# A hybrid decoder step: the squares of x and their sums moved from ScalarE and VectorE to GpSimd

## The chip, the cores and the metric

The kernel is one launch on one core of a Trainium2 chip. The metric is the device time of that core in microseconds, as the median of several executions. The core has five instruction streams that run beside each other and meet only at semaphores: TensorE (PE in the profile) for matrix products, VectorE (DVE) and ScalarE (ACT) for elementwise work, GpSimd (POOL), and SyncE (SP), which here only starts transfers. Each engine executes its own stream strictly in order, so a wait at one instruction holds everything behind it on that engine.

## The reference, cut to what matters

The reference is one layer of a decoder for 256 prompt tokens and 64 sample tokens (8 sequences of 8), 320 columns in all, with a model width of 2048. What matters here is how it starts:

```
h = x * rsqrt(mean(x * x, axis=-1) + 1e-6) * g_attn      # RMSNorm
z = h @ w_in                                             # one combined projection, then split
# forget gates, gated linear attention (4 heads), forgetting attention (8 heads, paged cache)
merged = sigmoid(gate_a) * (o_gla @ w_pa) + sigmoid(gate_b) * (o_fox @ w_pb)
x = x + merged @ w_o
x = x + (silu(h2 @ w_gate) * (h2 @ w_up)) @ w_down       # h2 = RMSNorm(x)
y = RMSNorm(x)
```

Everything is float32. The mean of the squares of x is needed per token, but only as a factor on the projected values: the kernel multiplies the unnormalised `x * g_attn` with the weights and scales the product afterwards by `rstd_x`.

## The kernel before

**Layout.** Features lie on the 128 partitions: x is 16 tiles (`KT`) of 128 partitions x 320 tokens. It lands in 8 transfers of two tiles each (`x_landed_0` to `x_landed_7`), in `x_raw`, the first half of the buffer `gates`. Weights come as units of 8 tiles of 128x128 (512 KB), through four slots. A float32 product is made of three matmuls in the fp32r format: every operand is split into `high` (rounded) and `low` (the rest), and PE adds high x high, high x low and low x high (lines 1017 to 1019, and 1239 to 1241 in the first stage).

**Preparing a weight unit.** `prepare(u)` is in two streams: ACT copies `weights_raw` to `weights_high` (line 413), DVE subtracts it from the raw one into `weights_low` (line 614) and counts `low_ready`, for which PE waits. DVE's subtraction reads two buffers in SBUF.

**The first stage** is written out by hand on each engine, and it is where the change sits.

- ACT, for each pair c of x tiles: two scaled copies to `a_high` (line 539), then the squares of the whole pair, 128x640, into one of two buffers `squares_x` (line 543, counted by `x_squared`), and from pair 2 on after a wait for the sum that frees the buffer. Units 1, 2 and 3 are prepared behind pairs 0, 3 and 4.
- DVE, for each pair: two `a_low` tiles (line 904, with two inputs in SBUF, `x_raw` and `a_high`, counted by `x_low_ready`), then one add of squares to `sum_x`, 128x640 (line 909 for pair 1, line 912 for pairs 2 to 7, counted by `x_summed`). Units 1, 2 and 3 are prepared behind pairs 0, 3 and 4 here too, and units 4, 5 and 6 behind pair 7.
- PE, for each pair: 12 matmuls with two weight units (lines 1239 to 1241), each after the `a_low` tile that it needs. That makes 96 matmuls in 8 pairs. Then it goes on with unit 4 (the first use of `multiply`, line 1017). After the first tile of unit 4 stand the two matmuls with a matrix of ones that add `sum_x` over the partitions (through line 1030); they wait for `x_summed` (line 1035).
- From that sum DVE and ACT make `rstd_x` (lines 659 to 663 of the program, and 423 and 424), with which all later products are scaled.
- POOL makes constants from the start: `ones`, `ident`, the row `scan_fox`, then eight masks (lines 343 to 366), counted by `constants_ready`. DVE waits for these only before the scan at line 680, PE at line 1054. After `constants_ready` POOL waits until x has been read and squared (lines 369 and 370), since `scan_gla` lies in `x_raw`. Each POOL operation waits for the one before (`link`).

**After the first stage** PE runs 526 further units in one stream. ACT and DVE prepare each unit two units ahead and read the products in between. The numbers of the slots and of the waits don't depend on the squares.

Of the kernel before, what the change touches and what calls it, by code (L numbers as in the profile page):

```python
# [11 lines left out]
ALU = mybir.AluOpType  # L12
ACT = mybir.ActivationFunctionType
# [17 lines left out]
KT = D // P  # L31
# [43 lines left out]
x_back_0 x_back_1 x_back_2 x_back_3 states_landed keys_landed values_landed  # L75
state_prompt_stored state_sample_stored kv_stored_0 kv_stored_1 lf_stored y_stored
high_ready low_ready units_multiplied jobs_read vector_steps scalar_steps pool_steps
ones_ready ident_ready constants_ready scan_ready x_high_ready x_low_ready x_squared x_summed x_sum_spread x_mean_ready x_rstd_rough
z_row_ready e_row_ready lf_rows_ready ga1_ready a2_multiplied z_all_ready e_all_ready c_rows_ready c_turned bias_done causal_turned head_rows_ready bias_ready batch_rows_ready
to_end_ready decay_ready gla_turned gla_v_ready gla_attn_ready gla_states_done gla_intra_done gla_sample_done  # L80
gla_states_ready gla_states_s_ready gla_o_done gla_inter_done r_ready swish_exp_ready gla_squares gla_sum_ready
# [19 lines left out]
def hybrid_step(nc, xT, cache_kT, cache_v, cache_lf, state_gla, page_table, gains_in, w_gla_a2, w_narrow, w_project,  # L101
                w_merge, w_out, w_gate_up, w_down_a, w_down_b, yT, state_prompt, state_sample, kT, vT, lfT):
    with ExitStack() as ctx:
        def sb(name, shape, dt=F32):
            return ctx.enter_context(nc.sbuf_tensor(name, shape, dt))
# [8 lines left out]
        gates = sb("gates", [P, 2 * KT, T])  # L114
# [21 lines left out]
        x_raw = gates[:, 0:KT, :]  # L136
        decay_all = gates[:, 24:28, :]
        gla_v = gates[0:CH, 28:32, :].rearrange("p a b -> p (a b)").rearrange("p (c v) -> p c v", c=NC + 1)
        squares_x = gates[:, 16:20, :].rearrange("p (c a) b -> p c (a b)", c=2)
        sum_x = gates[:, 20:22, :].rearrange("p a b -> p (a b)")  # L140
        mean_x, tmp_x = gates[:, 16, :], gates[:, 17, :]
        z_all, e_all = gates[:, 16:20, :], gates[:, 20:24, :]
# [74 lines left out]
        def bank(b, a=0, n=512, rows=P):  # L217
            return psum[0:rows, b, a:a + n]
# [16 lines left out]
        on = {name: ctx.enter_context(nc.semaphore(name)) for name in SIGNALS}  # L235
# [91 lines left out]
        def _(pool):  # L327
            steps = [0]

            def link(instruction):  # L330
                steps[0] += 1
                instruction.then_inc(on["pool_steps"], 1)
                pool.wait_ge(on["pool_steps"], steps[0])
# [5 lines left out]
            link(pool.memset(scan_fox, 1.0))  # L339
            link(pool.memset(scan_fox[:, 0:1], 0.0))  # L340
            link(pool.memset(scan_fox[:, SEQ:T].rearrange("p (c t) -> p c t", t=NT)[:, :, 0:1], 0.0))
            pool.wait_ge(on["ones_ready"], 1)
            link(pool.affine_select(out=later, in_=ones[:, :], compare_op=ALU.is_gt, fill=0.0, base=0,
                                    pattern=[[-1, P]], channel_multiplier=1))
# [22 lines left out]
            pool.sem_inc(on["constants_ready"], 1)  # L367

            pool.wait_ge(on["x_low_ready"], KT)
            pool.wait_ge(on["x_squared"], KT // 2)  # L370
            link(pool.memset(scan_gla, 1.0))
            link(pool.memset(scan_gla[:, 0:SEQ].rearrange("p (c t) -> p c t", t=CH)[:, :, 0:1], 0.0))
            pool.memset(scan_gla[:, SEQ:T].rearrange("p (c t) -> p c t", t=NT)[:, :, 0:1], 0.0
# [24 lines left out]
        def _(act):  # L398
# [7 lines left out]
            def prepare(u):  # L406
                if u >= UNITS:
                    return
                act.wait_ge(landed[u % SLOTS], 16 * (u // SLOTS + 1))
                if u >= SLOTS:  # L410
                    act.wait_ge(on["units_multiplied"], u - SLOTS + 1)
                n = tiles_of(u) * P
                act.activation(high[:, u % SLOTS, 0:n], raw[:, u % SLOTS, 0:n], ACT.Copy).then_inc(on["high_ready"], 1)  # L413
# [122 lines left out]
            for c in range(8):  # L536
                act.wait_ge(on[f"x_landed_{c}"], 16)
                for k in (2 * c, 2 * c + 1):
                    act.activation(a_high[:, k, :], x_raw[:, k, :], ACT.Copy, scale=gains[:, G_ATTN + k:G_ATTN + k + 1]
                                   ).then_inc(on["x_high_ready"], 1)  # L540
                if c >= 2:
                    act.wait_ge(on["x_summed"], max(1, c - 2))
                act.activation(squares_x[:, c % 2, :], x_raw[:, 2 * c:2 * c + 2, :].rearrange("p a b -> p (a b)"), ACT.Square
                               ).then_inc(on["x_squared"], 1)
                if c in (0, 3, 4):
                    prepare(1 + (0, 3, 4).index(c))

# [25 lines left out]
            for c in range(CHUNKS):  # L573
                final = c == CHUNKS - 1
                for s in range(U_CHUNK):
# [10 lines left out]
                    if 4 <= s <= 4 * CT and s % 4 == 0:  # L586
                        f = s // 4 - 1
# [13 lines left out]
        def _(dve):  # L601
            steps = [0]

            def link(instruction):
                steps[0] += 1
                instruction.then_inc(on["vector_steps"], 1)
                dve.wait_ge(on["vector_steps"], steps[0])

            def prepare(u):
                if u >= UNITS:  # L610
                    return
                dve.wait_ge(on["high_ready"], u + 1)
                n = tiles_of(u) * P
                dve.tensor_tensor(low[:, u % SLOTS, 0:n], raw[:, u % SLOTS, 0:n], high[:, u % SLOTS, 0:n].bitcast(F32),  # L614
                                  ALU.subtract).then_inc(on["low_ready"], 1)
# [285 lines left out]
            for c in range(8):  # L901
                for k in (2 * c, 2 * c + 1):
                    dve.wait_ge(on["x_high_ready"], k + 1)
                    dve.scalar_tensor_tensor(out=a_low[:, k, :], in0=x_raw[:, k, :], scalar=gains[:, G_ATTN + k:G_ATTN + k + 1],  # L904
                                             in1=a_high[:, k, :].bitcast(F32), op0=ALU.mult, op1=ALU.subtract
                                             ).then_inc(on["x_low_ready"], 1)
                dve.wait_ge(on["x_squared"], c + 1)
                if c == 1:
                    link(dve.tensor_tensor(sum_x, squares_x[:, 0, :], squares_x[:, 1, :], ALU.add))
                    dve.sem_inc(on["x_summed"], 1)  # L910
                if c > 1:
                    link(dve.tensor_tensor(sum_x, sum_x, squares_x[:, c % 2, :], ALU.add))
                    dve.sem_inc(on["x_summed"], 1)
                if c in (0, 3, 4):
                    prepare(1 + (0, 3, 4).index(c))

# [38 lines left out]
            for c in range(CHUNKS):  # L955
                final = c == CHUNKS - 1
                for s in range(U_CHUNK):
# [14 lines left out]
                    if s < 4 * CT and s % 4 == 2:  # L972
                        f = s // 4
# [4 lines left out]
                    if 4 <= s <= 4 * CT and s % 4 == 0:  # L978
                        f = s // 4 - 1
# [27 lines left out]
        def _(pe):  # L1007
# [18 lines left out]
            def turn(out, in_, rows, at=0):  # L1026
                return pe.transpose(out, in_, ident[at:at + rows, at:at + rows])  # L1027

            def add(out, lhsT, rhs, start=False, stop=False):
                return pe.matmul(out, lhsT, rhs, start=start, stop=stop, skip_group_check=True)  # L1030

            def first_turn(s, n):
                if s == 2 and n == 0:
                    pe.wait_ge(on["ones_ready"], 1)
                    pe.wait_ge(on["x_summed"], 7)
                    add(bank(7, 0, T), ones[:, :], sum_x[:, 0:T], start=True)
                    add(bank(7, 0, T), ones[:, :], sum_x[:, T:2 * T], stop=True).then_inc(on["x_sum_spread"], 1)
                if s == 4 and n < GH:
                    h = n
                    if h == 0:  # L1040
                        pe.wait_ge(on["a2_landed"], 16)
                        pe.wait_ge(on["ga1_ready"], 1)
                    pe.matmul(bank(2 + h, 0, T), w_a2[:, h * DK:(h + 1) * DK], ga1, start=True, stop=True
                              ).then_inc(on["a2_multiplied"], 1)
                if s == 6 and n == 0:
                    pe.wait_ge(on["ident_ready"], 1)
                    pe.wait_ge(on["c_rows_ready"], 1)
                    for k in range(2):
                        turn(bank(2, FH * k, FH), c_rows[:, k * P:(k + 1) * P], FH, 64)
                    for a in range(2):  # L1050
                        last = turn(bank(2, FH * (2 + a), FH), c_four[:, a, :], FH, 64)
                    last.then_inc(on["c_turned"], 1)
                if s == 6 and n == 2:
                    pe.wait_ge(on["constants_ready"], 1)
                    for a in range(2):
                        last = turn(bank(5, SAMPLE * a, SAMPLE), causal_four[:, a, :], SAMPLE)
                    last.then_inc(on["causal_turned"], 1)
                    minus = minus_head[64:64 + FH, :]
                    add(bank(6, 0, SAMPLE, SAMPLE), minus, c_rows[:, SEQ:T], start=True)
                    add(bank(6, SAMPLE, SEQ, SAMPLE), minus, c_rows[:, 0:SEQ], stop=True).then_inc(on["bias_done"], 1)  # L1060
                if s == 8 and n == 2:
                    pe.wait_ge(on["lf_past_landed"], 16 * NB * PAGES)
                    add(bank(7, 0, P, SAMPLE), lf_past[:, 0, :], later, start=True)
                    add(bank(7, 0, P, SAMPLE), lf_past[:, 1, :], ones[:, :])
                    add(bank(7, P, P, SAMPLE), lf_past[:, 1, :], later, stop=True).then_inc(on["bias_done"], 1)
# [326 lines left out]
```

## Time and profile before

| what | us |
|---|---|
| median of 3 runs | 1906.95 (1905.32 to 1907.64) |
| the profiled execution | 1908.32 |
| its span | 1906.5 |
| PE busy | 1880.9 (99%) |
| DVE busy | 973.2 (51%) |
| ACT busy | 688.9 (36%) |
| POOL busy | 17.1 (1%), 47 instructions |

The span is the time from the first to the last instruction in the trace; the 1.8 us that are missing to the execution's own time lie around it. "Busy" is the share in which an engine executes; an idle engine that nobody waits for costs nothing. PE is busy almost throughout, so what lengthens or shortens the kernel is time in which PE waits, or in which it runs at its lower clock. PE's row in 40 slices of 47.7 us begins with a 7 and then shows only 9s until the last slice, so nearly all of its waiting is at the start.

### The profile page before, as it was taken

How to read it: one execution, taken by the hardware profiler on the slowest of the kernel's cores; microseconds unless marked ns; L12 is line 12 of the kernel's file. 1: busy time of each engine (PE TensorE's matmuls, PEld its weight loads, DVE VectorE, ACT ScalarE, POOL GpSimd, SP SyncE). 2: the span in 40 equal slices, each digit the busy share in tenths (PEclk: the TensorE clock that was granted, in tenths of full speed). 3: DMA queues.
4: the chain of work that ended last, by engine and by line, in shares of the span. 5: the costliest groups of instructions: out<-in, count | busy, mean ns of one | idle time of the engine just before them, and what ended most of it. 6: DMA issues, size and time to landing. Idle time of an engine off the chain costs nothing.

```text
span 1906.5 us, 31235 instructions
## 1 busy us (share of the span) xinstructions
PE 1880.9 (99%) x13022; PEld 1832.7 (96%) x13022; DVE 973.2 (51%) x1348; ACT 688.9 (36%) x928; POOL 17.1 (1%) x47
## 2 busy tenths in 40 slices
PE   7999999999999999999999999999999999999996
PEld 7899989998999999999999999999999999999996
DVE  7474446445544644565554444444444444444454
ACT  5333323332332335334443333333333333333343
POOL 1000000000000000000000000000000000000000
PEclk9999999999999999999999999999999999999998
DMA  6365427444643554455444445454454444544453
GB/s 228 110 192 172 160 94 229 155 156 140 202 156 122 183 174 144 140 187 169 147 146 152 152 129 163 154 155 143 132 176 148 155 132 141 171 155 147 132 145 108
DMA packets 129343, 295.27 MB, mean 155 GB/s; under 512 B 15770, under 2 KB 59298, under 8 KB 129202
## 3 DMA queue, kind: packets, MB, share of 16 engines
q1 hardware_dynamic: 121666, 284.54, 47.7%
q10 hardware_dynamic: 7504, 8.72, 1.3%
q8 instruction: 103, 1.69, 0.4%
q14 instruction: 38, 0.31, 0.0%
q0 software_dynamic: 32, 0.01, 0.0%
HBM read 283.25 MB, written 9.97 MB: 154 GB/s over the span
## 4 chain that ended last, share of the span: by engine, by line
PE 95%; DVE 2%; issue 1%; ACT 1%; DMA 0%; DVEq 0%; SPq 0%
PE banks L1017 30%; PE banks L1018 29%; PE banks L1019 29%; PE banks L1030 3%; PE banks L1027 1%; ACT weights_high L413 1%; PE banks L1085 1%; PE banks L1117 1%; PE banks L1093 0%; DVE a_low L904 0%; DVE weights_low L614 0%; DVE gates L854 0%; DMA weights_raw<-in_w_project 0%; DVE gates L856 0%; PE banks L1074 0%
## 5 line engine op out<-in xcount | busy, mean ns | idle before, releaser
L614 DVE TENSOR_TENSOR weights_low<-weights_raw,weights_high 128x1024 fp32r<-128x1024 f32 (+2 forms) x530 | 607.2, 1146 | 575.6 <-ACT weights_high L413 571.9
L413 ACT ACTIVATE weights_high<-weights_raw 128x1024 fp32r<-128x1024 f32 (+2 forms) x530 | 525.1, 992 | 655.8 <-PE banks L1019 650.4
L1017 PE MATMUL banks<-a_high,weights_high 128*128 128x320 f32 x2224 | 715.9, 322 | 0.4 <-DVE weights_low L614 0.4
L1019 PE MATMUL banks<-a_high,weights_low 128*128 128x320 f32 x2224 | 688.1, 309 | 0.0
L1018 PE MATMUL banks<-a_low,weights_high 128*128 128x320 f32 x2224 | 688.0, 309 | 0.0
L1017 PE MATMUL banks<-b_high,weights_high 128*128 128x320 f32 x1664 | 514.9, 309 | 0.5 <-DVEq L855 0.4
L1018 PE MATMUL banks<-b_low,weights_high 128*128 128x320 f32 x1664 | 514.2, 309 | 0.0
L1019 PE MATMUL banks<-b_high,weights_low 128*128 128x320 f32 x1664 | 514.2, 309 | 0.0
L1017 PEld LDWEIGHTS banks<-a_high,weights_high 128*128 128x128 f32 x2224 | 418.7, 188 | 20.6 <-issue 14.9
L1018 PEld LDWEIGHTS banks<-a_low,weights_high 128*128 128x128 f32 x2224 | 419.2, 189 | 0.6
L1019 PEld LDWEIGHTS banks<-a_high,weights_low 128*128 128x128 f32 x2224 | 418.4, 188 | 0.0
L1017 PEld LDWEIGHTS banks<-b_high,weights_high 128*128 128x128 f32 x1664 | 312.3, 188 | 1.7 <-DVEq L855 1.5
L1018 PEld LDWEIGHTS banks<-b_low,weights_high 128*128 128x128 f32 x1664 | 312.3, 188 | 0.1
L1019 PEld LDWEIGHTS banks<-b_high,weights_low 128*128 128x128 f32 x1664 | 312.3, 188 | 0.0
L589 ACT ACTIVATE a_high<-area 128x320 fp32r<-128x320 f32 x44 | 20.8, 473 | 158.8 <-DVEq L985 158.8
L585 ACT ACTIVATE area<-area 128x320 f32<-128x320 f32 x44 | 20.8, 472 | 135.5 <-DVEq L977 135.5
L981 DVE TENSOR_TENSOR area<-banks,area 128x320 f32<-128x320 f32 x44 | 21.6, 492 | 50.7 <-PE banks L1019 50.7
L653 DVE TENSOR_TENSOR gates<-banks,rstd_x 128x320 f32<-128x320 f32 x32 | 15.7, 492 | 61.8 <-PE banks L1019 61.8
L1030 PE MATMUL banks<-area 128*32 128x128 f32 (+5 forms) x516 | 47.1, 265 | 0.0
L975 DVE TENSOR_TENSOR area<-banks,area 128x320 f32<-128x320 f32 x44 | 21.6, 492 | 49.8 <-PE banks L1019 49.8
L1030 PEld LDWEIGHTS banks<-area 128*32 128x32 f32 (+3 forms) x516 | 43.7, 149 | 3.2 <-issue 3.2
L888 DVE TENSOR_TENSOR gates<-banks,gates 128x320 f32<-128x320 f32 x64 | 31.4, 491 | 20.4 <-PE banks L1019 20.4
(209 smaller groups left out, 738.0 us busy)
## 6 DMA issues: line engine op xcount, KB each, us to landing
weights_raw<-in_w_gate_up SPq DMA_DIRECT2D x176, 512.0 KB, 3.4
weights_raw<-in_w_project SPq DMA_DIRECT2D x160, 512.0 KB, 3.5
weights_raw<-in_w_down_a SPq DMA_DIRECT2D x64, 384.0 KB, 3.1
weights_raw<-in_w_down_b SPq DMA_DIRECT2D x64, 320.0 KB, 2.9
weights_raw<-in_w_merge SPq DMA_DIRECT2D x32, 512.0 KB, 3.3
weights_raw<-in_w_out SPq DMA_DIRECT2D x32, 512.0 KB, 3.6
area<-in_cache_kT SPq DMA_DIRECT2D x128, 64.0 KB, 2.5
area<-in_cache_v SPq DMA_DIRECT2D x128, 64.0 KB, 2.9
```

The lines of the kernel that those rows point to most:

```text
L413: act.activation(high[:, u % SLOTS, 0:n], raw[:, u % SLOTS, 0:n], ACT.Copy).then_inc(on["high_ready"], 1)
L585: act.activation(silu_g, gate_s, ACT.Silu).then_inc(on["silu_ready"], 1)
L589: act.activation(a_high[:, f, :], hidden, ACT.Copy).then_inc(on["hidden_high_ready"], 1)
L614: dve.tensor_tensor(low[:, u % SLOTS, 0:n], raw[:, u % SLOTS, 0:n], high[:, u % SLOTS, 0:n].bitcast(F32), ALU.subtract).then_inc(on["low_r ...
L888: link(dve.tensor_tensor(a, bank((J_FFN + J_CHUNK * c + 2 * CT + m) % 2, 0, T), a, ALU.add))
L975: link(dve.tensor_tensor(gate_s, bank((J_FFN + J_CHUNK * c + 2 * f) % 2, 0, T), rstd, ALU.mult))
L981: link(dve.tensor_tensor(up_s, bank((J_FFN + J_CHUNK * c + 2 * f + 1) % 2, 0, T), rstd, ALU.mult))
L1017: pe.matmul(bank(b, 0, T), w_high, x_high[:, k, :], start=first and n == 0, stop=False, skip_group_check=True)
L1018: pe.matmul(bank(b, 0, T), w_high, x_low[:, k, :], start=False, stop=False, skip_group_check=True)
L1019: done = pe.matmul(bank(b, 0, T), w_low, x_high[:, k, :], start=False, stop=last and n == tiles - 1, skip_group_check=True)
L1027: return pe.transpose(out, in_, ident[at:at + rows, at:at + rows])
L1030: return pe.matmul(out, lhsT, rhs, start=start, stop=stop, skip_group_check=True)
```

## The change

GpSimd makes the squares and the sums. As soon as pair c of x has landed it multiplies the pair with itself, 128x640 (for pair 0 straight into `sum_x`, for the others into one buffer `squares_x`), and adds the result to `sum_x`: 8 multiplications and 7 additions, each after the one before. The `Square` of ACT and the add of DVE are gone, with their waits. The eight masks, which POOL made at the start, come behind the 15 operations. `x_summed` is counted once, after the last. The wait for `x_squared` at line 370 is gone.

```diff
@@ POOL, behind scan_fox and ahead of the masks @@
+            for c in range(8):
+                pool.wait_ge(on[f"x_landed_{c}"], 16)
+                x_pair = x_raw[:, 2 * c:2 * c + 2, :].rearrange("p a b -> p (a b)")
+                if c == 0:
+                    link(pool.tensor_tensor(sum_x, x_pair, x_pair, ALU.mult))
+                else:
+                    link(pool.tensor_tensor(squares_x, x_pair, x_pair, ALU.mult))
+                    link(pool.tensor_tensor(sum_x, sum_x, squares_x, ALU.add))
+            pool.sem_inc(on["x_summed"], 1)
@@ POOL, behind the masks @@
             pool.wait_ge(on["x_low_ready"], KT)
-            pool.wait_ge(on["x_squared"], KT // 2)
@@ ACT, per pair @@
-                if c >= 2:
-                    act.wait_ge(on["x_summed"], max(1, c - 2))
-                act.activation(squares_x[:, c % 2, :], x_raw[:, 2 * c:2 * c + 2, :].rearrange("p a b -> p (a b)"), ACT.Square
-                               ).then_inc(on["x_squared"], 1)
@@ DVE, per pair @@
-                dve.wait_ge(on["x_squared"], c + 1)
-                if c == 1:
-                    link(dve.tensor_tensor(sum_x, squares_x[:, 0, :], squares_x[:, 1, :], ALU.add))
-                    dve.sem_inc(on["x_summed"], 1)
-                if c > 1:
-                    link(dve.tensor_tensor(sum_x, sum_x, squares_x[:, c % 2, :], ALU.add))
-                    dve.sem_inc(on["x_summed"], 1)
@@ PE, unit 4, ahead of the matmuls with ones @@
-                    pe.wait_ge(on["x_summed"], 7)
+                    pe.wait_ge(on["x_summed"], 1)
```

How the instructions stand in the program, not in time. DVE's first stage before, from the first weight unit (`weights_low`) to the read of the sum (`gates<-banks`); `a_low` are the low parts of x, `gates<-gates` the adds of squares:

```order
L614 TENSOR_TENSOR weights_low<-weights_raw,weights_high 128x1024
L904 SCALAR_TENSOR_TENSOR a_low<-gates,gains,a_high 128x320 x2
L614 TENSOR_TENSOR weights_low<-weights_raw,weights_high 128x1024
L904 SCALAR_TENSOR_TENSOR a_low<-gates,gains,a_high 128x320 x2
L909 TENSOR_TENSOR gates<-gates 128x640
L904 SCALAR_TENSOR_TENSOR a_low<-gates,gains,a_high 128x320 x2
L912 TENSOR_TENSOR gates<-gates 128x640
L904 SCALAR_TENSOR_TENSOR a_low<-gates,gains,a_high 128x320 x2
L912 TENSOR_TENSOR gates<-gates 128x640
L614 TENSOR_TENSOR weights_low<-weights_raw,weights_high 128x1024
```

The same place after, on to the three units behind pair 7 (line numbers are those of the changed kernel):

```order
L618 TENSOR_TENSOR weights_low<-weights_raw,weights_high 128x1024
L908 SCALAR_TENSOR_TENSOR a_low<-gates,gains,a_high 128x320 x2
L618 TENSOR_TENSOR weights_low<-weights_raw,weights_high 128x1024
L908 SCALAR_TENSOR_TENSOR a_low<-gates,gains,a_high 128x320 x6
L618 TENSOR_TENSOR weights_low<-weights_raw,weights_high 128x1024
L908 SCALAR_TENSOR_TENSOR a_low<-gates,gains,a_high 128x320 x2
L618 TENSOR_TENSOR weights_low<-weights_raw,weights_high 128x1024
L908 SCALAR_TENSOR_TENSOR a_low<-gates,gains,a_high 128x320 x6
L618 TENSOR_TENSOR weights_low<-weights_raw,weights_high 128x1024 x3
L663 TENSOR_SCALAR gates<-banks 128x320
```

The seven adds are gone; the order of all else on DVE is the same. POOL's stream from `ident` on before (`area` and `keep_gla` are masks and scan rows):

```order
L337 AFFINE_SELECT ident<-ident 128x128
L339 MEMSET area 8x320
L340 MEMSET area 8x1
L341 MEMSET area 8x8
L343 AFFINE_SELECT area<-ones 128x128
L345 MEMSET keep_gla 64x128
L346 AFFINE_SELECT keep_gla<-keep_gla 64x128
```

And after, at the same place (`gates<-gates` are the squares, L346 and L348, and the sums, L349; ten more such rows follow before the mask `area<-ones`):

```order
L337 AFFINE_SELECT ident<-ident 128x128
L339 MEMSET area 8x320
L340 MEMSET area 8x1
L341 MEMSET area 8x8
L346 TENSOR_TENSOR gates<-gates 128x640
L348 TENSOR_TENSOR gates<-gates 128x640
L349 TENSOR_TENSOR gates<-gates 128x640
L348 TENSOR_TENSOR gates<-gates 128x640
L349 TENSOR_TENSOR gates<-gates 128x640
```

Fifteen operations of 128x640 now stand between the scan row and the masks; the masks follow in the order that they had.

## Rows read from the trace of the kernel before

**Rows 1.** The chain that ended last, 24 to 30 us (start, length, what).

```profile
25.52 0.74 DVE gates L912
...
26.40 1.24 DVE weights_low L614
...
27.68 0.41 PE banks L1017
```

**Rows 2.** Who waited for whom, PE, whole run (us in total, times, longest).

```profile
PE banks L1239 <- DVE a_low L904: 8.1, 1, 8.1
PE banks L1239 <- DVE weights_low L614: 1.2, 2, 1.0
...
PE banks L1017 <- DVE weights_low L614: 0.4, 1, 0.4
```

**Rows 3.** Timeline of PE, the first stage (start, length, engine, line, operation).

```profile
15.43 0.47 PE L1240 MATMUL banks<-a_low,weights_high 128*128 128x320 f32 x1
15.70 0.47 PE L1241 MATMUL banks<-a_high,weights_low 128*128 128x320 f32 x1
...
26.82 0.31 PE L1240 MATMUL banks<-a_low,weights_high 128*128 128x320 f32 x1
26.97 0.31 PE L1241 MATMUL banks<-a_high,weights_low 128*128 128x320 f32 x1
```

**Rows 4.** Timelines of ACT and DVE, the first stage and DVE's scan.

```profile
6.42 1.01 ACT L539 ACTIVATE a_high<-gates,gains 128x320 fp32r<-128x320 f32 x2 [0.31 <-DMA gates<-in_xT]
...
6.22 1.22 DVE L614 TENSOR_TENSOR weights_low<-weights_raw,weights_high 128x1024 fp32r<-128x1024 f32 x1 [4.92 <-ACT weights_high L413]
7.36 1.01 DVE L904 SCALAR_TENSOR_TENSOR a_low<-gates,gains,a_high 128x320 fp32r<-128x320 f32 x2
9.71 1.23 DVE L614 TENSOR_TENSOR weights_low<-weights_raw,weights_high 128x1024 fp32r<-128x1024 f32 x1 [1.34 <-ACT weights_high L413]
10.86 1.01 DVE L904 SCALAR_TENSOR_TENSOR a_low<-gates,gains,a_high 128x320 fp32r<-128x320 f32 x2
11.78 0.82 DVE L909 TENSOR_TENSOR gates<-gates 128x640 f32<-128x640 f32 x1
12.75 1.01 DVE L904 SCALAR_TENSOR_TENSOR a_low<-gates,gains,a_high 128x320 fp32r<-128x320 f32 x2
...
43.34 0.81 DVE L680 TENSOR_TENSOR_SCAN aux<-area,gates 8x320 f32<-8x320 f32 x1
```

**Rows 5.** Timeline of POOL, its masks.

```profile
2.37 0.29 POOL L343 TENSOR_SCALAR_AFFINE_SELECT area<-ones 128x128 f32<-128x128 f32 x1
...
6.37 2.10 POOL L364 TENSOR_SCALAR_AFFINE_SELECT area<-area 64x64 f32<-64x64 f32 x3
8.53 0.39 POOL L366 COPY area<-area 64x256 f32<-64x256 f32 x1
```

**Rows 6.** Line 364 alone, up to 6.5 us (duration in ns, min/median/max).

```profile
L364 POOL TENSOR_SCALAR_AFFINE_SELECT area<-area x1: 1221/1221/1221, 6.4 to 6.4; 64x64 f32<-64x64 f32 x1
```

**Rows 7.** Timelines of POOL and DVE around 125 us.

```profile
125.19 1.37 POOL L387 CAST batch_rows<-ident 64x256 fp32r<-64x256 f32 x2 [79.10 <-PE banks L1030]
...
123.93 1.23 DVE L614 TENSOR_TENSOR weights_low<-weights_raw,weights_high 128x1024 fp32r<-128x1024 f32 x1
...
125.48 0.81 DVE L795 TENSOR_TENSOR b_low<-area,b_high 128x640 fp32r<-128x640 f32 x1
126.21 1.42 DVE L614 TENSOR_TENSOR weights_low<-weights_raw,weights_high 128x1024 fp32r<-128x1024 f32 x1
```

**Rows 8.** Groups of POOL by line and shape (count, busy us, mean ns of one).

```profile
L371 POOL MEMSET gates<- 128x320 f32 x1 | 0.4, 366 | 16.7 <-DVE a_low L904 16.7
...
L336 POOL MEMSET ident<- 128x128 f32 x1 | 0.2, 206 | 0.0
```

**Rows 9.** Busy time in stretches of 5 us (PE, PEld, DVE, ACT, POOL, PEclk, DMA, GB/s).

```profile
40.00:45.00 5.00, 5.00 (x16) 3.81 (x17) 3.08 (x6) 1.89 (x3) 1.39 (x3) 0.51 0.33 110
45.00:50.00 5.00, 5.00 (x30) 5.00 (x29) 2.90 (x5) 1.91 (x4) 1.09 (x1) 0.80 0.35 108
```

More of the change, by code:

```diff
@@ L77 @@
 high_ready low_ready units_multiplied jobs_read vector_steps scalar_steps pool_steps
-ones_ready ident_ready constants_ready scan_ready x_high_ready x_low_ready x_squared x_summed x_sum_spread x_mean_ready x_rstd_rough
+ones_ready ident_ready constants_ready scan_ready x_high_ready x_low_ready x_summed x_sum_spread x_mean_ready x_rstd_rough
 z_row_ready e_row_ready lf_rows_ready ga1_ready a2_multiplied z_all_ready e_all_ready c_rows_ready c_turned bias_done causal_turned head_rows_ready bias_ready batch_rows_ready
@@ L138, in hybrid_step @@
         gla_v = gates[0:CH, 28:32, :].rearrange("p a b -> p (a b)").rearrange("p (c v) -> p c v", c=NC + 1)
-        squares_x = gates[:, 16:20, :].rearrange("p (c a) b -> p c (a b)", c=2)
+        squares_x = gates[:, 16:18, :].rearrange("p a b -> p (a b)")
         sum_x = gates[:, 20:22, :].rearrange("p a b -> p (a b)")
```

## The prediction

> **What bounds the kernel now.** I read the page first: PE is busy for 99% of the span, so only time in which PE waits or runs at its lower clock can be won or lost. Then the waits of PE: the first stage has 8.1 us for the first `a_low` tile, 1.2 for weight units and 0.4 at unit 4, 9.7 together [rows 2]. The chain that ended last shows whose pace that stage follows: up to 27.64 us it is DVE, the add and then `weights_low`, and PE starts unit 4 at 27.68, 0.04 us after DVE has the low part of that unit [rows 1]. Ahead of these stand `a_low` and add in turn, hardly with a gap [rows 4].
>
> But PE is nearly a bound of its own there. Its last first-stage matmul starts at 26.97 and the array can take the next 0.15 us later [rows 3], so PE waited only 27.68 - 27.12 = 0.56 us for unit 4. The reason is its clock: until about 16 us matmuls start 0.27 us apart, from then on 0.15 us apart [rows 3]. The first spacing is that of a stretch with a granted clock of 0.51, 1.2 GHz (16 matmuls in 5 us there, against 30 in the next 5, which are partly at full rate) [rows 9]. So a DVE without its adds can bring unit 4 forward by those 0.5 us, the time for which PE now waits, and hardly more.
>
> **The change part by part.**
>
> *DVE loses 7 adds.* From the start of one (11.78) to the start of the next `a_low` (12.75) are 0.97 us [rows 4]; seven times about 0.96 are 6.7 us off DVE's stretch up to 27.64.
>
> *ACT loses 8 squares.* DVE sets the pace, and ACT gets further ahead; I cost this at nothing. Unit 1 is no earlier, since its raw weights land no earlier.
>
> *POOL gains 15 operations of 128x640, before the masks.* The trace has no POOL operation with two inputs. The nearest rows: a memset of 320 elements a partition takes 366 ns and of 128 elements 206 ns, which makes 0.83 ns an element; which leaves 0.1 us fixed [rows 8]; the copy of 256 elements takes 0.39 us [rows 5], of which one pass at that rate is 0.21 and 0.18 is fixed. With one pass over 640 elements an operation costs 0.18 + 0.53 = 0.71 us, with two passes, one for each input, 0.18 + 1.07 = 1.25, and with the whole copy scaled by 2.5 and doubled 1.96. I take two passes: 1.25 us, of which 1.07 is the pass itself.
>
> *Contention of POOL and DVE.* Here lies the forecast. In the first stage POOL's affine select of 64x64 took 1.22 us, where the other two of its group took (2.10 - 1.22) with their gap, about 0.3 each [rows 5, 6]. It started at 6.37, while DVE's `weights_low` ran from 6.22 to 7.44 [rows 4], and it ended at 7.59, right after it. At 125 us it is the same on both sides. Two casts take 1.37 us, of which the second starts during DVE's two-input subtraction (125.48, 0.81) and is held until that ends; DVE's next operation, at 126.21, then takes 1.42 where the same one at 123.93 took 1.23 [rows 7]. The 0.19 us are one pass over the cast's 256 elements (0.21). So a DVE operation with two inputs in SBUF and a POOL operation that reads SBUF exclude each other; neither is slowed in proportion, the later one waits; and when both queue they take turns. All of DVE's work up to low part 6 is of that kind: `a_low` reads `x_raw` and `a_high`, `weights_low` the raw and the high weights.
>
> The Trainium skill, "SBUF — State Buffer", section "Who interferes with whom", says that a DVE instruction with two SBUF inputs and a GpSimd instruction that reads SBUF share a read interface, and the second to issue blocks until the first is done. By that rule, the trace agrees (1.22 us against 0.3). The same skill's "GPSIMD Engine Reference", section 3.1, gives 4497 ns for a two-input add of 2048 elements, so by its rate an estimate of 1.41 us for 640; with it the passes below would be 1.23 us instead of 1.07 and the sum 2.4 us higher. No run here shows that figure yet.
>
> *The sum.* Once x lands, POOL has always an operation ready, and between the end of DVE's unit 0 (7.44) and `a_low` of pair 7 DVE has 19 operations (16 `a_low`, 3 units). Taking turns, all 15 POOL operations fall in between, so their passes add to DVE's time; POOL's fixed part lies beside the DVE operation. The end of low part 4 is then: 27.64, less 6.7 for the adds, less the 1.3 us for which DVE was idle before unit 1 (POOL's passes now fill it) [rows 4], plus 15 x 1.07 = 16.05, which is 35.7 us. The last `a_low` is one unit spacing (1.15 us, from 6.22 to 7.36 without the wait) earlier, at 34.5; its pair's 12 matmuls at 0.147 end at 36.3, so PE starts unit 4 at 36.3 where it was 27.7: 8.6 us later. POOL's sums are done at about 32, so the matmuls with ones don't wait. If PE is at 1.2 GHz for those 12, it costs 12 x 0.12 = 1.4 more, and a further spell like that of 40 to 50 us would cost 5 x 0.49 + 5 x 0.20 = 3.4 [rows 9]. The clock's term is between 0 and 4.8. I take 1.4: DVE gives PE a pair of tiles every 2 x (0.46 + 1.07) = 3.1 us (two `a_low` take 0.92, from 10.86 to 11.78 [rows 4]), and the 12 matmuls of a pair take 1.8 us at full rate and 3.2 at half, so PE has gaps if it is fast and none if it is slow. Behind unit 4 PE is the bound, and nothing gives the delay back: 8.6 + 1.4 = 10.0 us. The profiled execution's 1908.3 becomes 1918.3; it lies 1.4 above the median, so the forecast for the median is 1906.95 + 10.0 = 1917.
>
> *The masks* come at 32 us plus POOL's 5.6 us for them (2.37 to 8.92 before, less the 0.9 in which it was held) [rows 5], about 38. DVE's scan needs them at 43.3 before [rows 4] and about 53 now; they are hidden by 15 us, and if that cover were gone the price would be what is missing of it. `scan_gla` waits for the last `a_low` as before and moves with it. SP's queue issues what it issued, in the same order; its weight loads wait for `low_ready` and slide with it, as does the time at which they are needed. Cost nothing.
>
> **The rivals.**
>
> *Short passes.* Turns as above, but one pass of 0.53 us: 15 x 0.53 = 8.0 us, which is what the adds and the idle time give back (6.7 + 1.3). With PE's tail of 0.6: +0.6 us, 1907.5. For it: only one-input rates are measured. Against it: two inputs need two reads if the engine reads one at a time.
>
> *No contention that counts.* Then DVE is done with pair 7 by 25.5 - 6 x 0.96 = 19.8 us [rows 1], PE works on without a gap, and ends its 96 matmuls at about 26.7. POOL starts at 6.4 and needs 15 x (1.25 + 0.1 for the semaphore) = 20.3, done at 26.7: PE goes through, -0.5 us, 1906.5. If an operation takes 1.96, POOL is done at 37 and PE stands at unit 4: +9. So even here little is to be won, and much to be lost above 1.4 us an operation. Against it: three places in the trace [rows 5 to 7].
>
> *DVE always goes first.* If POOL gets through only when DVE has nothing queued, DVE runs ahead up to low part 6 at 27.6 - 6.7 + 2 x 1.15 = 23.2, and POOL's 15 operations, one of which fits into DVE's idle time, come after: 23 + 14 x 1.35 = 42. PE then stands at unit 4 from 27 to 42, and its matmuls after that start at 1.2 GHz: +14 + 1.4, 1922. For it: DVE's queue is always full. Against it: the cast got in between two DVE operations that followed each other closely [rows 7].
>
> *The other side: faster.* No contention, and the spell at the lower clock from 40 to 50 us doesn't come: it costs 3.4 us [rows 9], and it would be gone if PE came to that point with a longer run at full rate. -0.5 - 3.4 = -3.9 us, 1903. It decides only if POOL is done before 27.3. Against it: nothing in the change touches the instructions around that point.
>
> **How the numbers follow.** A measurement of this kernel tells a difference of about 0.2%, 3.8 us. Chances: the forecast's turns with long passes 0.62 (all slower), DVE first 0.08 (slower), short passes 0.11 (same), no contention 0.16 (0.11 same, 0.05 slower through a long POOL), the other side 0.03 (faster). So faster 0.03, same 0.22, slower 0.75. The range: upwards the pass by the bound of 1.96 - 0.18 would give +20, which I leave out mostly; a pass of 1.4 us with a clock term of 1.4 gives 1922, and this is also DVE first. Downwards a pass of 0.75 gives 1909 with no clock term, and I go to 1908 to take in part of the two cases that end near no change. Range 1908 to 1923.
>
> **What would show it.** In the profile of the changed kernel: POOL's 15 operations with durations well above 1.3 us, 1.5 to 2.3 when held; DVE's `a_low` with means well above 0.55 us, near 1.5; POOL done with the sums at 30 to 35 us; PE waiting for `a_low` and `weights_low` for 10 us or more beyond the 9.7 of now, in eight portions; unit 4 at 34 to 38 us; everything behind shifted by a constant. The matmuls with ones wait for nothing. I am wrong if `a_low` stays at 0.55 us; if it does and PE waits at the ones, it was POOL's own time.

## The result and the profile after

| | before | after |
|---|---|---|
| median of 6 runs each, us | 1906.61 | 1917.41 (1916.16 to 1918.36) |
| the profiled execution, us | 1908.32 | 1917.24 |
| its span, us | 1906.5 | 1915.5 |

The ratio is 1.0057, with a 95% interval of 1.0046 to 1.0068: slower by about 10.8 us (8.8 to 13.0 by the interval). The forecast was 1917.

The timeline of POOL in the changed kernel (start, length, engine, line, operation; from there in brackets the idle time before and its releaser) shows the 15 operations; the first five and the last stand here. Those of lines 346 and 348 are squares, those of line 349 sums:

```profile
6.19 2.22 POOL L346 TENSOR_TENSOR gates<-gates 128x640 f32<-128x640 f32 x1 [3.90 <-DMA gates<-in_xT]
9.55 1.25 POOL L348 TENSOR_TENSOR gates<-gates 128x640 f32<-128x640 f32 x1 [1.14 <-DMA gates<-in_xT]
10.88 2.42 POOL L349 TENSOR_TENSOR gates<-gates 128x640 f32<-128x640 f32 x1
13.37 1.39 POOL L348 TENSOR_TENSOR gates<-gates 128x640 f32<-128x640 f32 x1
14.84 1.69 POOL L349 TENSOR_TENSOR gates<-gates 128x640 f32<-128x640 f32 x1
...
32.42 1.67 POOL L349 TENSOR_TENSOR gates<-gates 128x640 f32<-128x640 f32 x1
```

A sum takes 1.67 us or more and most squares 1.38. One is different: the second began while DVE was idle, and took 1.25 us. The first began 0.1 us after DVE's `weights_low` (6.07 to 7.30) and took 2.22, so the engine that comes second waits. DVE's timeline over the same time, which answers to [rows 4]:

```profile
6.07 1.23 DVE L618 TENSOR_TENSOR weights_low<-weights_raw,weights_high 128x1024 fp32r<-128x1024 f32 x1 [4.77 <-ACT weights_high L421]
7.21 2.00 DVE L908 SCALAR_TENSOR_TENSOR a_low<-gates,gains,a_high 128x320 fp32r<-128x320 f32 x2
9.73 2.16 DVE L618 TENSOR_TENSOR weights_low<-weights_raw,weights_high 128x1024 fp32r<-128x1024 f32 x1 [0.51 <-ACT weights_high L421]
11.81 9.77 DVE L908 SCALAR_TENSOR_TENSOR a_low<-gates,gains,a_high 128x320 fp32r<-128x320 f32 x6
21.50 2.59 DVE L618 TENSOR_TENSOR weights_low<-weights_raw,weights_high 128x1024 fp32r<-128x1024 f32 x1
24.01 3.29 DVE L908 SCALAR_TENSOR_TENSOR a_low<-gates,gains,a_high 128x320 fp32r<-128x320 f32 x2
27.22 2.27 DVE L618 TENSOR_TENSOR weights_low<-weights_raw,weights_high 128x1024 fp32r<-128x1024 f32 x1
29.41 6.49 DVE L908 SCALAR_TENSOR_TENSOR a_low<-gates,gains,a_high 128x320 fp32r<-128x320 f32 x6
35.82 2.42 DVE L618 TENSOR_TENSOR weights_low<-weights_raw,weights_high 128x1024 fp32r<-128x1024 f32 x2
```

Six `a_low` take 9.77 us in a row where two took 1.01 before. Line 908 alone, in a stretch with two of them (min/median/max in ns), gives both prices: 1844 with a sum in between, 1537 with a square. Free, it is 545 (e2 below).

```profile
L908 DVE SCALAR_TENSOR_TENSOR a_low<-gates,gains,a_high x2: 1537/1690/1844, 11.8 to 13.6; 128x320 fp32r<-128x320 f32 x2
```

So a square takes 0.99 us from DVE and a sum 1.30. Twelve of the 16 `a_low` and all three `weights_low` between them are held once each, which makes 15, as many as POOL has operations. The last three `a_low`, after POOL's last sum, are free again. PE pays. Its waits, which answer to [rows 2], and its way into unit 4:

```profile
PE banks L1236 <- DVE a_low L908: 13.3, 7, 8.9
PE banks L1236 <- DVE weights_low L618: 2.1, 2, 1.1
```

```profile
22.75 0.31 PE L1237 MATMUL banks<-a_low,weights_high 128*128 128x320 f32 x1
22.90 0.31 PE L1238 MATMUL banks<-a_high,weights_low 128*128 128x320 f32 x1
25.69 0.60 PE L1236 MATMUL banks<-a_high,weights_high 128*128 128x320 f32 x1 [2.48 <-DVE a_low L908]
26.09 0.47 PE L1237 MATMUL banks<-a_low,weights_high 128*128 128x320 f32 x1
26.36 0.47 PE L1238 MATMUL banks<-a_high,weights_low 128*128 128x320 f32 x1
...
38.74 0.31 PE L1014 MATMUL banks<-a_high,weights_high 128*128 128x320 f32 x1
...
39.18 1.24 PE L1027 MATMUL banks<-gates,ones 128*128 128x320 f32 x4
```

Unit 4 starts at 38.74 instead of 27.68, 11.06 us later, and the matmuls with ones (line 1027) wait for nothing. Before the 2.48 us of idle time PE's matmuls start 0.15 us apart, behind it 0.27 us. The stretches of 5 us (PE, PEld, DVE, ACT, POOL, PEclk, DMA, GB/s) show the lower clock there, 0.50, and the spell of [rows 9] again:

```profile
20.00:25.00 5.00, 2.25 (x12) 1.76 (x12) 5.00 (x4) 2.00 (x2) 4.84 (x3) 0.99 0.10 39
25.00:30.00 5.00, 2.76 (x8) 1.99 (x9) 5.00 (x4) 0.00 (x0) 4.76 (x4) 0.50 0.31 105
30.00:35.00 5.00, 4.77 (x17) 4.12 (x17) 5.00 (x5) 0.00 (x0) 4.54 (x6) 0.50 0.92 301
...
50.00:55.00 5.00, 5.00 (x19) 3.81 (x18) 3.67 (x8) 2.36 (x4) 1.31 (x3) 0.72 0.44 124
55.00:60.00 5.00, 5.00 (x35) 4.79 (x34) 2.98 (x5) 1.83 (x4) 1.16 (x1) 0.94 0.35 110
```

In this execution the spell costs 5 x 0.28 + 5 x 0.06 = 1.7 us in place of 3.4. So of the 11.06 us some 9.3 remain, and the span is longer by 9.0.

### The profile page after: what moved, and what is told of

It reads as the page before. It is cut to its first block, busy times and chain, and to the rows that moved or that the text cites. A ratio compares the mean times of both kernels' runs of the same rounds, so it can differ in the third digit from the quotient of the medians.

```text
span 1915.5 us, 31234 instructions
## 1 busy us (share of the span) xinstructions
PE 1884.4 (98%) x13022; PEld 1834.4 (96%) x13022; DVE 984.8 (51%) x1341; ACT 683.3 (36%) x920; POOL 44.8 (2%) x62
## 3 DMA queue, kind: packets, MB, share of 16 engines
q8 instruction: 103, 1.69, 0.4%
## 4 chain that ended last, share of the span: by engine, by line
PE 97%; DVE 2%; DMA 0%; ACT 0%; DVEq 0%; SPq 0%; issue 0%
PE banks L1014 31%; PE banks L1015 30%; PE banks L1016 30%; PE banks L1027 3%; PE banks L1024 1%; DVE a_low L908 1%; PE banks L1082 1%; PE banks L1114 1%; PE banks L1090 0%; DVE weights_low L618 0%; DMA weights_raw<-in_w_project 0%; PE banks L1071 0%; DVE gates L1001 0%; PE banks L1040 0%; PE banks L1236 0%; PE banks L1120 0%
## 5 line engine op out<-in xcount | busy, mean ns | idle before, releaser
L1014 PEld LDWEIGHTS banks<-a_high,weights_high 128*128 128x128 f32 x2224 | 418.5, 188 | 19.6 <-issue 14.5
```

What stands on the lines that cost most here:

```text
L1014: pe.matmul(bank(b, 0, T), w_high, x_high[:, k, :], start=first and n == 0, stop=False, skip_group_check=True)
```

## The experiments

The theory: a DVE operation with two inputs in SBUF and a POOL operation that reads SBUF exclude each other for the time of the pass over the elements, and take turns. The experiments start from the changed kernel; only e3 is written as an edit of the kernel before. Each is compared with runs of the kernel before that stood beside it, 1906.40 us for e1 to e4 and 1907.48 for e5 to e7. Where squares are left out or replaced (e1, e2, e5, e7), the outputs are not those of the reference. "Unit 4" below is 0.44 us before the matmuls with ones where PE doesn't wait for the sum.

### e1: no squares

```diff
-            for c in range(8): ...        # the 15 operations
+            link(pool.memset(sum_x, 8.0))
```

> The changed kernel with the 15 GpSimd operations left out: one memset gives sum_x a constant, so the squares of x are made nowhere and the outputs have a norm factor of 1 in the first RMSNorm. It shows the most that freeing VectorE and ScalarE of this work can bring. Theory (VectorE and GpSimd take turns at reading SBUF): a_low stays at 0.55 us, the last one ends near 20 us, and TensorE is the bound of the first stage: unit 4 at about 26.8 us in place of 27.7, so 1905.5 to 1906.5, under 0.1% below the kernel before. Rival (the loss comes from something other than the 15 operations, such as the masks' place): unit 4 stays near 38 us and the time at 1917.

Measured: 1904.68 us against 1906.40, ratio 0.9992 (0.9982 to 1.0001): a little below what was expected, and not clear of no change. `a_low` had a median of 544 ns, and the last began at 19.0. Unit 4 came at 24.4, 2.4 us before what was expected. The timeline of PE shows why:

```profile
11.70 0.47 PE L1231 MATMUL banks<-a_high,weights_low 128*128 128x320 f32 x1
11.97 0.43 PE L1229 MATMUL banks<-a_high,weights_high 128*128 128x320 f32 x1
12.23 0.32 PE L1230 MATMUL banks<-a_low,weights_high 128*128 128x320 f32 x1
12.38 0.31 PE L1231 MATMUL banks<-a_high,weights_low 128*128 128x320 f32 x1
```

The spacing goes from 0.27 to 0.15 at 12 us, not at 16 as in [rows 3]. Between the first six matmuls and the rest PE waited 0.36 us instead of 1.0, and the rest began at 10.2 instead of 11.0. From there to the end of the 96 it took 14.2 us instead of 16.1, most of it because it reached the short spacing sooner. With the 0.56 us of PE's wait at unit 4 this makes 0.8 + 1.9 + 0.56 = 3.3 us. So a kernel in which this work costs nothing gains at most 0.2% by the interval, and without the 15 operations the whole loss is gone.

### e2: as busy, but writing only

```diff
-                    link(pool.tensor_tensor(...))    # each of the 15
+                    link(pool.memset(gates[:, 16:20, :], 1.0))    # 128x1280, then a constant in sum_x
```

> The changed kernel with each of the 15 two-input operations replaced by a memset of 128x1280, which only writes and by the memset rows should take about 1.17 us; then a constant in sum_x. The squares are left out. GpSimd is as busy over the first stage as in the changed kernel, but reads nothing. Theory (only reads exclude each other): a_low stays at 0.55 us, GpSimd is done at about 26 us, unit 4 at about 27, time as without the squares, 1905.5 to 1907.5. Rival (any busy GpSimd, its writes or its traffic, slows VectorE): a_low well above 0.55 us, unit 4 at 33 us or later, 1912 or more.

Measured: 1905.88 us, ratio 0.9996 (0.9986 to 1.0005). POOL and `a_low` (ns, min/median/max) in this kernel:

```profile
14.60 1.17 POOL L346 MEMSET gates<- 128x1280 f32 x1
```

```profile
L906 DVE SCALAR_TENSOR_TENSOR a_low<-gates,gains,a_high x16: 545/547/551, 7.2 to 18.9; 128x320 fp32r<-128x320 f32 x16
```

Fifteen operations of 1.17 us, one behind the other, and not one `a_low` took more than 551 ns. A busy POOL as such, its writes and its semaphores are out; it is the reading. Unit 4 began at 24.3, as in e1 and not at 27, and then PE waited 1.57 us at the matmuls with ones, for POOL's last memset.

### e3: ScalarE squares, GpSimd only sums

```diff
+            for c in range(1, 8):                  # POOL, ahead of the masks; ACT stays as in the kernel before
+                pool.wait_ge(on["x_squared"], c + 1)
+                link(pool.tensor_tensor(sum_x, sum_x if c > 1 else squares_x[:, 0, :], squares_x[:, c % 2, :], ALU.add))
+                pool.sem_inc(on["x_summed"], 1)
-                ...                                # DVE: the seven adds and their wait for x_squared
```

> ScalarE squares as in the kernel before, GpSimd makes only the 7 sums, VectorE none: 7 operations in place of 15. Theory (each GpSimd operation takes 1.17 us from VectorE): low part of unit 4 ends at 19.6 + 7 x 1.17 = 27.8 us, unit 4 starts at 28 to 28.5, time within 1 us of the kernel before, 1906.5 to 1908; a_low mean near 1.0 us. Rival (a loss that doesn't depend on the number of operations, as GpSimd in the stage at all): 1912 or more. Rival (GpSimd's own time decides): sums done before 27 us, no effect on a_low, 1906.

Measured: 1910.63 us, ratio 1.0025 (1.0014 to 1.0035). This lies between the expectations, and none of them has it: 4.2 us of loss with 7 operations, where 15 lose 10.8. The low part of unit 4 was due at 27.8 and came at 30.2, and unit 4 itself at 33.3. Three terms explain these 2.4 us. A sum costs 1.30 us, not 1.17, which is 0.9 over seven. DVE stood idle for 0.5 us at 14 us. And the 19.6 us of the expectation left out DVE's idle time before unit 1, as if POOL filled it; here POOL's first sum began only at 11.3, and DVE stood idle before unit 1 for 1.55 us:

```profile
9.62 1.23 DVE L618 TENSOR_TENSOR weights_low<-weights_raw,weights_high 128x1024 fp32r<-128x1024 f32 x1 [1.55 <-ACT weights_high L417]
11.28 1.90 POOL L344 TENSOR_TENSOR gates<-gates 128x640 f32<-128x640 f32 x1 [8.99 <-ACT gates L547]
```

The three make 2.95 us; 0.3 come back because DVE began 0.3 us sooner, and 0.2 because the seven sums together took 8.9 us and not 9.1. Then the clock:

```profile
20.00:25.00 5.00, 1.85 (x6) 1.21 (x6) 5.00 (x4) 5.00 (x9) 4.39 (x4) 0.74 0.43 147
25.00:30.00 5.00, 4.98 (x20) 4.72 (x21) 5.00 (x7) 0.45 (x1) 4.44 (x8) 0.57 0.82 264
```

PE had little to do from 20 to 25 us, its clock fell, and when DVE was ready, PE was behind: 3.1 us from the low part of unit 4 to its first matmul. The theory has the direction, but the lower clock adds to what DVE loses. In this trace the spell of [rows 9] is missing, the granted clock is 1.00 from 40 to 50 us; so of the 5.6 us at unit 4 only 2.1 are left in the span.

### e4: the masks first again

```diff
+            (the eight masks, as in the kernel before)
             for c in range(8): ...        # the 15 operations
-            (the eight masks)
```

> The changed kernel with the masks back in front of the squares. Theory: the 15 operations still fall between VectorE's operations, only from 8.9 us on, so the first pair of a_low is not held; the sums end at about 37 us, unit 4 starts at 37 to 40 us, time 1915 to 1919. Rival (the masks' new place costs a good part of the loss, by holding VectorE at 34 to 43 us or by coming late): 1912 or less.

Measured: 1916.27 us, ratio 1.0049 (1.0032 to 1.0066). The sums ended at 34.9, two microseconds before what I expected, and unit 4 came at 38.5, as expected; the new place of the masks costs nothing that can be seen. They themselves are held where they stand in the changed kernel: the two selects of `keep_gla` in its line 358 take 1.58 us there, and the same two 0.63 here.

### e5: half the elements, the same number of turns

```diff
-                    link(pool.tensor_tensor(squares_x, x_pair, x_pair, ALU.mult))
-                    link(pool.tensor_tensor(sum_x, sum_x, squares_x, ALU.add))
+                    link(pool.tensor_tensor(squares_x[:, 0:T], x_raw[:, 2 * c, :], x_raw[:, 2 * c, :], ALU.mult))
+                    link(pool.tensor_tensor(sum_x[:, 0:T], sum_x[:, 0:T], squares_x[:, 0:T], ALU.add))
```

> The changed kernel with GpSimd's 15 operations, but 14 of them on one tile of 320 in place of a pair of 640, so half of the squares are left out. Same number of turns, half the elements. Theory (what is taken from VectorE is the pass over the elements; with the passes measured in the changed kernel, 0.99 us for a square and 1.30 for a sum, 0.5 and 0.65 here): a_low about 1.05 us behind a square and 1.2 behind a sum, all passes together 8.5 us, low part of unit 4 at 28 us, unit 4 at 28.5 to 31 with TensorE's lower clock, time 1906.5 to 1910. Rival (a fixed price per operation, for the turn itself): a_low stays near 1.5 us and the time at 1914 or more.

Measured: 1909.78 us, ratio 1.0011 (1.0001 to 1.0020), within the expected range. `a_low` took 1003 ns with a square in between and 1154 with a sum, so 0.46 and 0.61 above its 545. The low part of unit 4 was ready at 28.0, as expected, and unit 4 came at 29.9. From half to full width the price rises by 0.53 us for a square and 0.69 for a sum: 1.66 and 2.16 ns an element, and almost nothing is left as a price of the turn. Six `a_low` in a row, 6.10 us here, 9.77 in the changed kernel:

```profile
11.33 6.10 DVE L907 SCALAR_TENSOR_TENSOR a_low<-gates,gains,a_high 128x320 fp32r<-128x320 f32 x6
```

### e6: all of it after the last a_low

```diff
+            pool.wait_ge(on["x_low_ready"], KT)
             for c in range(8): ...        # the 15 operations
```

> The changed kernel with all 15 operations held back until the last a_low is done, so that nothing of them falls between VectorE's a_low tiles. It gives GpSimd's own time and the price if VectorE always went first. Theory: a_low stays at 0.55 us, the last ends near 19.5 us, TensorE ends its 96 matmuls near 25 and does the first tile of unit 4, then waits at the matmuls with ones until GpSimd has the sums: 19.5 + 15 operations of 1.25 to 1.6 us = 40 to 43 us, 12 to 15 us behind the kernel before, and then starts at 1.2 GHz: 1919 to 1924. Rival (GpSimd alone is much quicker, and only the taking of turns made it slow, below 0.9 us an operation): sums at 33 us or before, 1912 or less.

Measured: 1923.44 us, ratio 1.0093 (1.0076 to 1.0109). POOL, once DVE was done, and PE's wait:

```profile
36.60 1.53 POOL L350 TENSOR_TENSOR gates<-gates 128x640 f32<-128x640 f32 x1
38.21 1.25 POOL L349 TENSOR_TENSOR gates<-gates 128x640 f32<-128x640 f32 x1
```

```profile
44.21 2.47 PE L1028 MATMUL banks<-gates,ones 128*128 128x320 f32 x4 [18.37 <-POOLq L351]
```

Undisturbed a square takes 1.25 us and a sum 1.53. The sums were done at 44.0, and PE stood for 18.4 us. So an order in which DVE always goes first would have cost more than the changed kernel does: e6 is 6.0 us slower, and it starts POOL later by only an operation or two. These prices also give an estimate for a POOL that disturbs nobody: POOL could begin its second square at about 8.5 us (as in e2), and 7 squares and 7 sums with 0.08 us between them end at 29.1. In the kernel before the matmuls with ones start at 28.22:

```profile
28.22 1.24 PE L1030 MATMUL banks<-gates,ones 128*128 128x320 f32 x4
```

So by this estimate GpSimd would bring nothing here even without any contention.

### e7: addition and multiplication exchanged

```diff
-                    link(pool.tensor_tensor(squares_x, x_pair, x_pair, ALU.mult))
-                    link(pool.tensor_tensor(sum_x, sum_x, squares_x, ALU.add))
+                    link(pool.tensor_tensor(squares_x, x_pair, x_pair, ALU.add))
+                    link(pool.tensor_tensor(sum_x, squares_x, x_pair, ALU.mult))
```

> In the changed kernel a square held VectorE for 0.99 us and a sum for 1.30. Here the operation with twice the same operand is an addition (x + x) and the one with two different operands a multiplication ((x + x) * x), so the values are not the squares' sums over all of x. If the operands decide (reading two buffers costs more than one buffer twice): the first stays at 1.38 us and the second at 1.69. If the operation decides (an addition costs more than a multiplication): the first takes 1.69 and the second 1.38. Time near the changed kernel's either way, 1914 to 1920.

Measured: 1917.16 us in one execution. Lines 348 and 349 of it (ns, min/median/max), held by DVE for the most part:

```profile
L348 POOL TENSOR_TENSOR gates<-gates x7: 1252/1380/2116, 9.2 to 30.6; 128x640 f32<-128x640 f32 x7
L349 POOL TENSOR_TENSOR gates<-gates x7: 1672/1688/2415, 10.5 to 32.0; 128x640 f32<-128x640 f32 x7
```

The addition now takes 1.38 and the multiplication 1.69, where in the changed kernel the multiplication takes 1.38 and the addition 1.70: the operands decide, not the operation. An operation with the same buffer twice is 0.3 us cheaper over 640 elements than one with two buffers.

## Why the prediction was right, point by point

- **DVE sets the pace, PE is close behind.** Right as to the changed kernel. But the most that could be won was put at 0.56 us, and e1 gained 3.3 us at unit 4, more than half of it because PE went over from the long spacing (0.27 us between starts) to the short one (0.15) 4 us sooner; the median gained 1.7. The step took the time at the long spacing as given. For the sum of the changed kernel it played no part.
- **Cost of a POOL operation.** 1.25 us by two passes; measured 1.25 for the square and 1.53 for the sum. The estimate of 1.41 us from the rate in the Trainium skill's "GPSIMD Engine Reference", section 3.1, is for an add of two inputs, and the sum here took 1.53.
- **Exclusion and turns.** Right, and shown: DVE's tiles are held by reading operations (changed kernel, e3 to e5, e7) and not by writing ones (e2). That they take turns shows in the count: 15 reading operations, and 15 of DVE's operations held once each. What was not varied is DVE's side. One place in the kernel before bears on it: at 125 us a cast of POOL and a DVE operation with one input in SBUF and one in PSUM (`banks`) ran together, and both took their free time, 0.40 and 0.48 us.

```profile
125.08 0.48 DVE L648 SCALAR_TENSOR_TENSOR fox_qkv<-banks,rstd_x 128x320 f32<-128x320 f32 x1
L387 POOL CAST batch_rows<-ident x1: 396/396/396, 125.2 to 125.2; 64x256 fp32r<-64x256 f32 x1
```

- **What the passes add up to.** Put at 15 x 1.07 = 16.05 us; measured 8 x 0.99 + 7 x 1.30 = 17.0. With it the low part of unit 4 comes out at 36.7; it was ready at 37.1, where 35.7 was forecast. The rest is DVE's idle time before unit 1: the sum took all 1.3 us of it as filled, and 0.51 were left, in which DVE waited for ACT's copy of unit 1.
- **PE's tail and the clock.** From the low part of unit 4 to its start were put 0.6 us, and 1.4 for the clock, 2.0 together; measured 1.7 in the changed kernel, and 3.1 in e3. The size is about right, but the way is another. The prediction had the last 12 matmuls at the long spacing and no gaps for a slow PE. In fact PE's last 24 matmuls ran 0.15 us apart; it was late because some two dozen before them, from 25.69 to 35.05, had run at 0.27, and because DVE's last three `a_low` came quickly again once POOL's sums were done.
- **The sign that failed.** PE was to wait 10 us or more beyond the 9.7 of before, in eight portions. It waited 13.3 + 2.1 = 15.4 us, 5.7 more. Much of the rest of the delay is in matmuls at the long spacing, not in waits. Unit 4 came at 38.7, just outside the 34 to 38 that were given.
- **The sum.** 8.6 + 1.4 = 10.0 us forecast; the profiled spans differ by 9.0, the medians by 10.8. That it fits so well is partly luck: unit 4 came 11.06 us later and not 10.0, and in the profiled execution the later spell at the lower clock, which the forecast left unchanged, was 1.7 us shorter. How long this spell is seems to be a matter of the execution rather than of the kernel: it cost 3.4 us in the traces of e1, e4 and e5, 1.7 in e2 and e7 and nothing in e3, and 24 executions of the kernel before lie between 1904.2 us at a mean granted clock of 0.997 and 1908.8 us at 0.995. So single profiled executions can't be compared to better than some 3 us.
- **The lower end of the range.** A pass of 0.75 us without a clock term gives 8.6 - 15 x 0.32 = 3.8 us, so about 1911, not the 1909 that is written; nothing hangs on it.
- **Masks, ACT, SP at nothing.** Right for the masks (e4), though they were held too and ended at 42.8 us, not at 38; DVE's scan began at 53.4. ACT had a small share, the 0.51 us above. For SP it was only argued: it doesn't show as a releaser of PE's waits.
- **The rivals.** Short passes fall by e5's slope of 1.66 and 2.16 ns an element, twice the 0.83 ns of one pass or more. No contention falls by `a_low`. "DVE first" was priced at 1922, and e6, which comes near it, measured 1923.4; but it isn't what happens. "The other side" rested on no contention, which fell; its other half, that the spell can be gone, is seen in e3's trace.

## What to carry to other kernels

Work moved from VectorE to GpSimd is not off VectorE if both read SBUF: each GpSimd operation took 0.99 to 1.30 us from VectorE where VectorE's own add had cost 0.96. Count each element a partition of such a GpSimd operation as VectorE's time, at 1.7 ns (one buffer twice) or 2.2 ns (two buffers), wherever VectorE's operations have two SBUF inputs and sit on the path. GpSimd's writes cost VectorE nothing (e2). And before moving work, ask what the freed engine is worth: here at most 0.2%, since PE was close behind.

## What the runs showed of the hardware that was not expected

- The price of a two-input GpSimd operation depends on whether the inputs are one buffer or two: 1.25 against 1.53 us for 128x640, alone; 1.66 against 2.16 ns an element as taken from VectorE; the same for addition and multiplication (e7).
- TensorE's short spacing came sooner where the early gap was smaller. With 0.36 us between its first two groups of matmuls the 0.15 us spacing began at 12 us (e1), with 1.0 us at 16 [rows 3], and with 1.1 us at 18 (changed kernel, with a second wait of 0.2 us in between). That the gap sets it is not shown; what else could was not tried.
- The granted clock of the profile doesn't show this first stretch: in the kernel before it reads 1.00 from 10 to 15 us, while matmuls start 0.27 us apart, the spacing that goes with 0.5 later on. The early rate has to be read from the spacing:

```profile
10.00:15.00 5.00, 4.00 (x15) 4.01 (x16) 4.71 (x8) 4.36 (x10) 0.00 (x0) 1.00 1.03 413
```

- A slower feeder costs twice. After 2.48 us in which PE had nothing to do (changed kernel), and after waits of 1.37, 1.03 and 1.33 us in a row (e3), the granted clock was 0.50 and 0.57 in the next stretch, and PE then was the one behind when the feeder had caught up (e3: 3.1 us).
